# Each 128x512 matmul of the large products issued as two 128x256 matmuls with a weight load each

**Trace summary.** One profiled execution on the slowest core, in us unless ns is written; L12 is line 12 of the kernel. 1 busy time (PEld: TensorE's weight loads), 2 busy tenths in 40 slices (PEclk: granted clock), 3 DMA queues, 4 the chain that ended last, 5 costly groups with the idle time before them and its releaser, 6 DMA issues.

```text
span 2739.6 us, 28637 instructions
## 1 busy us (share of the span) xinstructions
PE 2693.0 (98%) x12452; PEld 1233.7 (45%) x12452; DVE 1034.3 (38%) x792; ACT 713.1 (26%) x537; POOL 105.7 (4%) x96
## 2 busy tenths in 40 slices
PE   7999999999999999999899999999999999999998
PEld 4444444444444444444444444444444444444443
DVE  8976534323323323321643333333333332222123
ACT  5226322222222222222432222222222222122221
POOL 0000020000000000011400000000000000000002
PEclk9999999999999999999999999999999999999999
DMA  5221222222222223242143223222222312222223
GB/s 227 98 93 62 93 87 106 103 87 108 102 90 97 110 87 117 98 165 106 60 156 122 92 92 114 101 92 103 111 92 95 119 63 106 105 102 90 103 105 122
DMA packets 23108, 286.39 MB, mean 105 GB/s; under 512 B 2560, under 2 KB 2688, under 8 KB 3968
## 3 DMA queue, kind: packets, MB, share of 16 engines
q1 hardware_dynamic: 23040, 285.37, 27.8%
HBM read 276.97 MB, written 8.39 MB: 104 GB/s over the span
## 4 chain that ended last, share of the span: by engine, by line
PE 96%; DVE 2%; issue 1%; ACT 0%; DMA 0%; DVEq 0%; POOL 0%; SPq 0%; ACTq 0%; POOLq 0%
PE psum L1061 31%; PE psum L1063 31%; PE psum L1062 31%; PE psum L1152 1%; PE psum L1177 0%; DVE region_b L982 0%; DVE region_a L971 0%; DVE wlo L694 0%; DVE stage L1049 0%; PE psum L1090 0%; PE psum L1163 0%; DMA region_b<-x_t 0%; DVE region_a L754 0%; DVE region_b L1044 0%; DVE work L743 0%
## 5 line engine op out<-in xcount | busy, mean ns | idle before, releaser
L684 DVE SCALAR_TENSOR_TENSOR wlo<-stage,whi 128x4096 f16<-128x4096 f32 (+2 forms) x133 | 539.7, 4058 | 1073.6 <-ACT whi L416 1073.4
L1061 PE MATMUL psum<-region_a,whi 128*128 128x512 f16 x2352 | 893.2, 380 | 14.1 <-issue 8.8
L1062 PE MATMUL psum<-region_a,whi 128*128 128x512 f16 x2352 | 892.9, 380 | 0.0
L1063 PE MATMUL psum<-region_a,wlo 128*128 128x512 f16 x2352 | 892.9, 380 | 0.0
L1061 PE MATMUL psum<-region_b,whi 128*128 128x512 f16 x1664 | 632.0, 380 | 8.7 <-DVE region_b L982 8.7
L1062 PE MATMUL psum<-region_b,whi 128*128 128x512 f16 x1664 | 631.7, 380 | 0.0
L1063 PE MATMUL psum<-region_b,wlo 128*128 128x512 f16 x1664 | 631.7, 380 | 0.0
L416 ACT ACTIVATE whi<-stage 128x4096 f16<-128x4096 f32 (+2 forms) x133 | 440.6, 3313 | 258.2 <-PE psum L1063 258.2
L1061 PEld LDWEIGHTS psum<-region_a,whi 128*128 128x128 f16 x2352 | 230.4, 98 | 297.9 <-issue 20.7
L1063 PEld LDWEIGHTS psum<-region_a,wlo 128*128 128x128 f16 x2352 | 230.4, 98 | 278.7 <-issue 2.1
L1062 PEld LDWEIGHTS psum<-region_a,whi 128*128 128x128 f16 x2352 | 230.5, 98 | 275.9 <-issue 1.7
(11 more groups left out here) (138 smaller groups left out, 762.3 us busy)
## 6 DMA issues: line engine op xcount, KB each, us to landing
stage<-w_ffn_in_chunks SPq DMA_DIRECT2D x44, 2048.0 KB, 7.9
stage<-w_gate_chunks SPq DMA_DIRECT2D x32, 2048.0 KB, 7.7
stage<-w_ffn_out_chunks SPq DMA_DIRECT2D x32, 1408.0 KB, 5.8
stage<-w_in_chunks SPq DMA_DIRECT2D x13, 2048.0 KB, 7.7
stage<-w_o_chunks SPq DMA_DIRECT2D x8, 2048.0 KB, 8.0
stage<-w_branch_chunks SPq DMA_DIRECT2D x8, 1664.0 KB, 6.7
region_b<-x_t SPq DMA_DIRECT2D x4, 1024.0 KB, 7.9
region_a<-x_t SPq DMA_DIRECT2D x2, 2048.0 KB, 9.5
```

The lines of the kernel that those rows point to most:

```text
L684: V.scalar_tensor_tensor(out=wlo[:, n0 % 2, 0:width], in0=stage[:, n0 % 2, 0:width], scalar=WSCALE, in1=whi[:, n0 % 2, 0:width], op0=ALU.m ...
L1061: mm(psum[:, bank, :], high, hk[0], start=start, stop=False)
L1062: mm(psum[:, bank, :], high, hk[1], start=False, stop=False)
L1063: return mm(psum[:, bank, :], wlo[:, slot, w_at:w_at + P], hk[0], start=False, stop=stop)
```

**Old kernel.**

| | before |
|---|---|
| median of three runs (lowest, highest) | 2742.12 us (2741.4, 2743.26) |
| span of the profiled execution | 2739.6 us |
| PE busy, matmuls | 2693.0 us (98%), 12452 |
| PEld busy, weight loads | 1233.7 us (45%), 12452 |
| DVE busy / ACT busy | 1034.3 us (38%) / 713.1 us (26%) |
| DMA mean rate | 105 GB/s |

**Computes.**

```python
h = rms_norm(x, norm_mix_pre)
z = h @ w_in                                  # columns split among four mixers
y_a = gmlp_mixer(za, ...) @ a_w_out;  y_b = sliding_window_attention(q, k, v, sinks) @ b_w_out
y_c = multiscale_pool(zc, c_w_map, c_scale);  y_d = conformer_conv(zd, ..., d_w_out)
merged = sum(sigmoid(h @ w_gate[i] + b_gate[i]) * y_i for the four y_i)
x = x + rms_norm(merged @ w_o, norm_mix_post)
gu = rms_norm(x, norm_ffn_pre) @ w_ffn_in
f = (silu(gu[..., :5632]) * gu[..., 5632:]) @ w_ffn_out
x = x + rms_norm(f, norm_ffn_post)
```

**Patch.**

`three` issues two matmuls of 256 tokens for each matmul of 512 tokens, one after the other, into the two halves of the same PSUM bank. Each of the two brings its own load of the same weight tile. The accumulation group of a bank is started by the first half's first matmul alone. Everything that calls `three` stays as it was.

```diff
             def three(bank, w_at, slot, hk, start, stop):
 
-                high = whi[:, slot, w_at:w_at + P]
-                mm(psum[:, bank, :], high, hk[0], start=start, stop=False)
-                mm(psum[:, bank, :], high, hk[1], start=False, stop=False)
-                return mm(psum[:, bank, :], wlo[:, slot, w_at:w_at + P], hk[0], start=False, stop=stop)
+                high, low = whi[:, slot, w_at:w_at + P], wlo[:, slot, w_at:w_at + P]
+                for i, (w, x) in enumerate(((high, hk[0]), (high, hk[1]), (low, hk[0]))):
+                    for c in range(2):
+                        cols = slice(c * S // 2, (c + 1) * S // 2)
+                        last = mm(psum[:, bank, cols], w, x[:, cols], start=start and i == 0 and c == 0,
+                                  stop=stop and i == 2, skip_group_check=True)
+                return last
```

**Forecast.** TensorE was taken to bound the kernel nearly everywhere; 2742 us plus 30 us for 12,048 more matmuls at 2.5 ns, with weight loads hidden, gave 2772 us, range 2758 to 2820 us.

**After the run.** Run time went up by 0.73%.

The changed kernel takes 2762.03 us (median of three runs, 2760.5 to 2763.71) where the kernel before takes 2742.12 us: a ratio of 1.0073, with a 95% interval of 1.0053 to 1.0093. That is 20 us slower, of the 30 us that were forecast.

A forecast was written before the change was run, and what follows sets the result against it.

The forecast's parts named there:

- the one term of the sum: On TensorE's large matmuls: 2.5 ns left over per matmul is paid by each of 12,048 more, costing 30 us.
- the rival in which these 2.5 ns belong to the columns: Two halves stream in exactly the time of one whole matmul; time stays at 2742 us; within 0.2% was given 12%.
- with little to spare: Weight load of each half matmul: takes 0.10 us, a half streams for 106.7 ns, so it was taken as hidden.
- The rival in which a load and a matmul need 113 ns together: A split pair takes 226 ns instead of 215.9, 121 us more, about 2863 us; no separate chance given.
- The doubled instruction stream of the loops may add a little: In TensorE's loops: twice the instructions may add a little time, unsized, so the range leans upward.

**Why the prediction was nearly right, and what it missed.**

The time came out slower, inside the range of 2758 to 2820 us, and 10 us below the 2772 us named as likeliest. The split itself cost 30 us, as forecast, and shorter instruction fetches at two jumps, for which its sum had no term, gave 10 us back.

**The main cause: 12,048 more matmul instructions, each with a fixed cost of 2.5 ns.** This was the one term of the sum, and it was sized rightly. The prediction took it from a difference: 215.9 ns from start to start, less 213.3 ns for 512 columns at 2.4 GHz. Turns of the FFN loop in three kernels, each turn 192 matmuls of 512 columns or as many columns in shorter ones, confirm it: 41.44 us with matmuls of 512 columns, 41.92 us with 256 and 42.88 us with 128, that is 2.5 ns for each of 192 and of 576 more matmuls. So the rival in which these 2.5 ns belong to the columns, with the time left at 2742 us, is out. The Trainium skill, page "TensorE: Matmul & The Clock Gate", section "Wait — 56ns, not 53.3ns?", states a fixed cost of about 2.5 ns per matmul at the full clock; these turns agree, with 2.5 ns.

**The weight load is hidden.** The prediction said that it fits "with little to spare", because a load is recorded at 98 ns and half a matmul streams for 107 ns. The conclusion held, the margin was wrong. With matmuls of 128 columns, 55.8 ns apart, the loads still cost nothing, and with 8,032 further loads beside matmuls of 512 columns the turn stayed at 41.44 us. The recorded duration of a load is not the interval at which loads can follow each other: in the kernel with the further loads two started 0.04 us apart. The rival in which a load and a matmul need 113 ns together, with 2863 us, was far off. It was read from a stream of f32 matmuls of 128 columns; why that stream goes no faster was not looked into.

**The step that failed: "The doubled instruction stream of the loops may add a little".** It took away 10 us. The gate loop is longer than what TensorE's sequencer holds, so each of its two jumps back waits for instructions to be fetched in packets of 16 KB; in the shorter FFN loop no packet came between 1464 and 2276 us and the branch took 0.2 us. The page before has these waits in its "issue" of 8.8 us. In the kernel before, the head of the loop lay at the end of a packet: two instructions after the jump it had to wait for the next packet as well, some 3 us more, and behind each long gap the clock fell to 1.2 GHz. The change put 3,420 more instructions in front of the loop, which moved its head by 92 places within a packet (3,420 is 13 x 256 + 92, with 256 instructions to a packet as an estimate from 126 matmuls and their loads between packets), and the second wait was gone. The Trainium skill, page "Runtime: NRT & Kernel Launch", section "Instruction fetch mechanics", tells of fetches in blocks of 256 instructions and of a stall at a taken branch whose target has to be fetched; the traces agree, with gaps of 1.8 to 5.6 us at these jumps. That the doubling moved the head out of a bad place and not into one was chance. The prediction had leaned its range upward for this term, and the time lay 4 us above the lower end.

Neither part had to be argued, since each was run without the other. A drain is an instruction that moves no data and took 8 ns here. Drains at the start of TensorE's program, where it waits for data anyhow, move the loop. The 92 added to the kernel before ended ahead of the first data; the 164 added to the changed kernel, which put the head back at the end of a packet, made its gate stage 0.4 us later:

| median, us | head of the gate loop at the end of a packet | head 92 instructions further |
|---|---|---|
| matmuls of 512 columns | 2741.9 (as before) | 2732.5 |
| matmuls of 256 columns | 2772.0 | 2762.0 (as changed) |

The 2762.0 us are from the first runs, the other three times were measured together on one chip. Down the columns the split costs 30.1 and 29.5 us, and 12,048 x 2.5 ns is 30.1 us. Along the rows the place of the loop is worth 9.4 and 10.0 us. The measured change goes from one corner to the opposite one: +30 and -10.

**What could have been seen beforehand.** The trace of the kernel before showed 8.8 us of "issue" in two waits on TensorE, for which the prediction's sum had no term. Both waits, of 4.1 and 4.7 us, stand right behind the gate loop's branch and were fetches of instructions, and a change to the length of the code in front of such a loop can turn that term either way: it took 10 us off here, and 164 drains put them back.

**What the split also costs at a jump.** When the branch is reached, about 16 matmuls are still in the queue. They cover 3.5 us of the fetch when they have 512 columns and 1.7 us when they have 256. With 256 columns the gaps were nevertheless as short as with 512 columns and a moved loop (1.9 and 2.2 us against 2.5 and 1.8 us), because the first packet was on its way 1.0 us after the branch had begun and not 3.5 and 2.8 us after it. With 512 columns a weight transfer kept the DMA engines busy until about then; in the last loop of the kernel with 128 columns, where no data moved at the jumps, the packet started 0.9 to 1.2 us after the branch had begun. That the fetch waited behind the transfer fits these times, but was not tried by itself.

**What to carry to other kernels.**

A split of a dense float16 matmul stream costs what the extra instructions cost, here 2.5 ns each at 2.4 GHz; weight loads could be left out of the sum at 256 and even at 128 columns. In these runs each added load repeated a tile that the load next to it brings as well; a new tile for every 128 columns was not run. Before a small difference is credited to an edit, the gaps at the loops' jumps back should be compared in both traces, since a change in code length can move them by 10 us. Where a long loop stalls there, a few idle instructions ahead of it can buy the time back: the kernel before became 9.4 us faster by 92 drains, which put its loop's head at a better place in a packet.

**What the hardware showed that was not expected.**

- Which loops stall: the FFN loop of the kernel with 128 columns, 1,536 matmuls and loads per turn, jumped back in 0.2 us. The gate loop, 1,848 matmuls and loads before, and the last loop with 128 columns, 2,112, took 3.3 to 5.8 us for the branch. With 256 columns the last loop has 1,056 and jumped in 0.2 us. So for these loops the length that is held lies between 1,536 and 1,848.
- At the end of a packet an instruction that is not there yet costs 3.1 to 4.1 us more: the second fetch of a jump started that much after the first.
- At the gate loop's jumps, gaps of 1.4 to 2.2 us of idle time left the clock at 2.4 GHz in five cases of six (the sixth, of 1.97 us, was followed by 3.4 us at 1.2 GHz). Both of 3.0 and 3.2 us (128 columns) and all four of 4.1 to 5.3 us were followed by a drop.
